# An adaLN attention and pooling block on 8 cores: h of two tiles made earlier, z of the first tile ahead of its fifth scores, a fold ahead of q, small constants packed

**Profiler page.** One profiled execution on the slowest core, in us unless ns is written; L12 is line 12 of the kernel. 1 busy time (PEld: TensorE's weight loads), 2 busy tenths in 40 slices (PEclk: granted clock), 3 DMA queues, 4 the chain that ended last, 5 costly groups with the idle time before them and its releaser, 6 DMA issues.

```text
span 643.4 us, 17608 instructions; the slowest of 8 cores (640.5 to 644.1 us)
## 1 busy us (share of the span) xinstructions
PE 605.4 (94%) x5861; PEld 347.3 (54%) x5960; DVE 497.1 (77%) x684; ACT 364.6 (57%) x662; POOL 228.1 (35%) x262
## 2 busy tenths in 40 slices
PE   5778799999999999999999999999999999999996
PEld 2234645655455555555555555555555555555553
DVE  2575247975878888888888888888888888888786
ACT  0226477675556555566666655655566555555572
POOL 3024453544333333333333333333333333333210
PEclk9999999999999999999999999999999999999999
DMA  8999998684534446564444455544344444344333
GB/s 229 315 224 278 193 248 284 94 174 122 163 109 133 134 137 134 141 133 138 129 138 140 130 119 141 141 136 143 103 135 121 140 133 134 106 100 100 100 92 131
DMA packets 97247, 96.36 MB, mean 150 GB/s; under 512 B 77444, under 2 KB 77956, under 8 KB 97032
## 3 DMA queue, kind: packets, MB, share of 16 engines
q1 hardware_dynamic: 90456, 72.69, 42.9%
q0 software_dynamic: 6704, 22.55, 13.2%
HBM read 67.69 MB, written 16.78 MB: 131 GB/s over the span
## 4 chain that ended last, share of the span: by engine, by line
PE 79%; DMA 9%; issue 3%; DVE 3%; POOL 2%; SPq 1%; ACT 1%; DVEq 0%; ACTq 0%; POOLq 0%
PE bank L508 33%; PE bank L662 16%; PE bank L524 8%; PE Sc L515 6%; PE O L635 6%; DMA sb_Wb<-w_in 4%; PE Sc L607 3%; PE bank L607 2%; DMA sb_shared<-w_ada 2%; DMA sb_shared<-w_uT 2%; DMA sb_xr<-norm_g 1%; PE bank L561 1%; POOL sb_rq L1483 1%; SPq L334 1%; DVE sb_shared L1233 1%
## 5 line engine op out<-in xcount | busy, mean ns | idle before, releaser
L508 PE MATMUL bank<-sb_Wb,sb_hT 128*128 128x512 bf16 x1055 | 249.4, 379 | 8.1 <-DMA sb_Wb<-w_in 4.1
L508 PEld LDWEIGHTS bank<-sb_Wb,sb_hT 128*128 128x128 bf16 x1096 | 100.6, 98 | 115.7 <-issue 7.1
L1039 ACT ACTIVATE sb_shared<-sb_shared 128x1024 bf16<-128x1024 f32 x96 | 102.6, 1069 | 56.8 <-DVE sb_shared L1233 56.4
L662 PE MATMUL bank<-sb_Wob,sb_late 128*128 128x512 bf16 x466 | 110.9, 379 | 2.8 <-DVE sb_qkn L1205 0.6
L1483 POOL TENSOR_TENSOR sb_rq<-sb_ssq,sb_mhalf 128x8 f32<-128x8 f32 x32 | 76.8, 2401 | 57.1 <-DVE sb_ssq L1182 57.1
L1499 POOL DMA_DIRECT2D out<-sb_xr x29 | 18.0, 620 | 175.5 <-DVE sb_xr L1275 175.5
L662 PEld LDWEIGHTS bank<-sb_Wob,sb_late 128*128 128x128 bf16 x496 | 45.7, 97 | 54.6 <-issue 1.7
L1268 DVE TENSOR_TENSOR sb_go<-bank,sb_gate 128x512 f32<-128x512 f32 x64 | 44.2, 690 | 34.9 <-PE bank L662 33.8
L1233 DVE TENSOR_TENSOR sb_shared<-bank,sb_biasT 128x1024 f32<-128x1024 f32 x53 | 64.4, 1215 | 0.3 <-PE bank L607 0.3
L1489 POOL TENSOR_TENSOR sb_rq<-sb_ssq,sb_mhalf 128x8 f32<-128x8 f32 x36 | 59.7, 1659 | 12.1 <-DVE sb_ssq L1188 12.1
L524 PEld LDWEIGHTS bank<-sb_hT,sb_Wb 128*128 128x128 bf16 x1024 | 59.5, 98 | 6.5
(11 more groups left out here) (108 smaller groups left out, 803.9 us busy)
## 6 DMA issues: line engine op xcount, KB each, us to landing
sb_xt<-xo SPq DMA_DIRECT2D x32, 512.0 KB, 4.0
sb_xr<-xo SPq DMA_DIRECT2D x32, 512.0 KB, 4.4
out<-sb_xr POOLq DMA_DIRECT2D x29, 512.0 KB, 3.0
sb_shared<-w_ada SPq DMA_DIRECT2D x17, 512.0 KB, 12.0
sb_Wb<-w_in POOLq DMA_DIRECT2D x10, 512.0 KB, 12.2
sb_xt<-xh SPq DMA_DIRECT2D x4, 512.0 KB, 14.2
sb_shared<-w_uT SPq DMA_DIRECT2D x4, 512.0 KB, 11.6
sb_Wob<-w_ada SPq DMA_DIRECT2D x4, 512.0 KB, 17.5
```

The costliest lines, as they stand in the source:

```text
L508: m = pe.matmul(bank[b][:, :], lhsT=hT_of(j)[:, kc, :], rhs=Wb[:, n, kc, :], start=(kc == 0), stop=(kc == 7))
L662: m = pe.matmul(bank[b][:, :], lhsT=yT[j % NYT][:, kc * 128:(kc + 1) * 128], rhs=Wob[:, kc, n * 512:(n + 1) * 512], start=(kc == 0), stop= ...
L1039: act.activation(out=p_of(j, u), in_=sbb[(biased(j, u) - 1) % 2], func=AF.Exp).then_inc(S["p_set"], 1)
```

**Old kernel.**

- time, median of 3: 646.43 us (645.39 to 747.44)
- profiled execution: 646.31 us, its span 643.4 us
- TensorE matmul busy: 605.4 us (94%)
- VectorE, ScalarE, GpSimd busy: 497.1, 364.6, 228.1 us (77, 57, 35%)
- chain that ended last: TensorE 79%, DMA 9%, VectorE 3%, GpSimd 2%, ScalarE 1%
- an exponential of 128x1024 (L1039): 1069 ns
- a scaling of h, 128x1024 (L1168): 1278 ns
- scores and pv step on the chain, in stage 5: 0.33 us, 0.35 us
- DMA: 97247 packets, 77444 of them under 512 B

**Reference program.**

```python
h = rms_norm(x, norm_g) * (1.0 + scale) + shift      # shift, scale, gate = split(c @ w_ada + b_ada)
q, k, v, u, z = split(h @ w_in)                      # 512, 512, 512, 512, 1024 columns
q, k = rms_norm(q, q_norm_g), rms_norm(k, k_norm_g)  # per head of 64, 8 heads
a_out = chunk_attention(q, k, v, rel_bias)           # chunk of 64 and 8 left chunks, clipped bias
p_out = multiscale_pool(u, w_pool, pool_scale)       # trailing means of 2, 4, 8, 16 minus the frame,
                                                     # then a linear map per group and a scale
y = concatenate([a_out, p_out]) * silu(z)
x = x + gate * (y @ w_out)
```

**Patch.** Six things are done. The small constants c, hv, gq2, gk2 and bcol come as one tensor `cols` with one load at the start (hv, gq2, gk2 and bcol had loads of their own behind the eighth piece of w_ada), and the four band matrices as one tensor `bands`; waits follow. The halo keys are turned into the two banks of `Sc` in turn. The last weighed piece of the shift sum is added in two halves, with a wait for each. Fold 4 stands ahead of the projection of q of tile 4. h of tile 6 is scaled and shifted on VectorE ahead of stage 5 (GpSimd shifted it in stage 5 before), h of tile 7 is scaled at the end of stage 5 and shifted on GpSimd there; x's statistics for tile 6 move ahead. In stage 5 z of tile 4 is projected before the fifth scores, the copy of q's turn stands ahead of the third exponential, and the first tanh of z ahead of the fifth. The core of the diff:

```diff
@@ -52,7 +52,7 @@
-ON_POOL = range(NHALO + 2, NHALO + 6)
+ON_POOL = range(NHALO + 3, NHALO + 6)
@@ -271,6 +259,9 @@
+        def halo_kT(j):
+            return S_bf[:, j % 2, 0:512]
+
         def hT_of(j):
@@ -360,11 +351,7 @@
                 staged(n, w_ada[n * 128:(n + 1) * 128, D:2 * D])
-            sp.dma_start(out=ident[:], in_=ident_d).then_inc(S["consts_in"], 16)
-            sp.dma_start(out=hv[:], in_=hv_d).then_inc(S["consts_in"], 16)
-            sp.dma_start(out=gq2[:], in_=gq2_d).then_inc(S["consts_in"], 16)
-            sp.dma_start(out=gk2[:], in_=gk2_d).then_inc(S["consts_in"], 16)
-            sp.dma_start(out=bcol[:], in_=bcol_d).then_inc(S["consts_in"], 16)
+            sp.dma_start(out=ident[:], in_=ident_d).then_inc(S["ident_in"], 16)
             load_x(0)
@@ -386,8 +373,7 @@
             sp.dma_start(out=biasT[:].rearrange("p a b -> p (a b)"), in_=biasT_d).then_inc(S["bias_in"], 16)
-            for dst, src in ((Ac0, Ac0_d), (Ap0, Ap0_d), (Ac, Ac_d), (Ap, Ap_d)):
-                sp.dma_start(out=dst[:], in_=src).then_inc(S["band_in"], 16)
+            sp.dma_start(out=bands[:], in_=bands_d).then_inc(S["band_in"], 16)
             sp.wait_ge(S["ng_set"], 1)
@@ -536,9 +522,9 @@
                 if j < NHALO:
-                    if j >= 1:
-                        pe.wait_ge(S["kT_set"], j)
-                    to = S_bf[:, 0, 0:512]
+                    if j >= 2:
+                        pe.wait_ge(S["kT_set"], j - 1)
+                    to = halo_kT(j)
                 else:
@@ -710,8 +696,8 @@
             def added(part):
-                pe.wait_ge(S["acc_added"], 3 * part + 3)
                 for i in range(2):
+                    pe.wait_ge(S["acc_added"], 3 * part + 3 + part * i)
                     pe.matmul(bank[2 * part + i][:, :], lhsT=ones[:], rhs=acc[:, part * D + i * 512:part * D + (i + 1) * 512], start=False, stop=True).then_inc(S["modsum"], 1)
@@ -770,8 +756,8 @@
             turn_k(NHALO)
+            fold_pool(4)
             proj(NHALO, 0, q_bank(NHALO), "q_mm", "qn_set", 1)
-            fold_pool(4)
             fold_pool(5)
@@ -796,9 +782,9 @@
             turn_h(a + 1, h_bank(a + 1))
+            proj(b, 4, z_bank(b, 0), "z0_mm", "z0_set", no(b))
             scores(b, 4)
             pv(b, 2)
-            proj(b, 4, z_bank(b, 0), "z0_mm", "z0_set", no(b))
             pv(b, 3)
@@ -1017,7 +1003,7 @@
                     act.wait_ge(S["s_mm"], unit(j - 2, 4))
-                act.activation(out=kT[:, j % NSLOT].rearrange("p a b -> p (a b)"), in_=S_bf[:, 0, 0:512] if j < NHALO else bank_bf[BKT][:, 0:512], func=AF.Copy).then_inc(S["kT_set"], 1)
+                act.activation(out=kT[:, j % NSLOT].rearrange("p a b -> p (a b)"), in_=halo_kT(j) if j < NHALO else bank_bf[BKT][:, 0:512], func=AF.Copy).then_inc(S["kT_set"], 1)
@@ -1090,15 +1076,15 @@
             copy_kT(NHALO)
+            stats(NHALO + 2)
+            cast_u(4)
             square_q(NHALO)
-            cast_u(4)
             cast_u(5)
...
             copy_qT(NHALO)
-            stats(NHALO + 2)
             copy_u(NHALO)
@@ -1112,12 +1098,14 @@
                     stats(s + 2)
+                if s == NHALO + 1:
+                    copy_qT(a)
                 expo(b, 2)
...
                     gate_half(0)
-                if not by_dma(a):
+                if not by_dma(a) and s > NHALO + 1:
                     copy_qT(a)
@@ -1129,7 +1117,7 @@
                 j = gated(s)[-1]
-                if s == NHALO + 3:
+                if s in (NHALO + 1, NHALO + 3):
                     tanh_z(j, 0)
@@ -1311,7 +1298,12 @@
             scale_h(1)
-            weigh(1, 2)
+            dve.wait_ge(S["stage_in%d" % BY_DVE[2]], 16 * 2)
+            dve.wait_ge(S["acc_added"], 5)
+            for i in range(2):
+                a = acc[:, D + i * 512:D + (i + 1) * 512]
+                kc = BY_DVE[2]
+                dve.scalar_tensor_tensor(out=a, in0=stage[kc][:, i * 512:(i + 1) * 512], scalar=c8[:, kc:kc + 1], in1=a, op0=ALU.mult, op1=ALU.add).then_inc(S["acc_added"], 1)
             dve.wait_ge(S["h_scaled"], 2)
@@ -1348,6 +1340,8 @@
             norm_q(NHALO)
+            scale_h(NHALO + 2)
+            shift_h(NHALO + 2)
@@ -1364,14 +1358,14 @@
                     sum_q(a)
-                if nxt is not None:
+                if nxt > NHALO + 3:
                     scale_h(nxt)
...
                 set_up(s, 1)
-                if nxt is not None and nxt not in ON_POOL:
+                if nxt > NHALO + 3 and nxt not in ON_POOL:
                     shift_h(nxt)
@@ -1403,6 +1397,10 @@
                 gate_z(gated(s)[-1], 0)
+                if s == NHALO + 1:
+                    scale_h(NHALO + 3)
+                    if NHALO + 3 not in ON_POOL:
+                        shift_h(NHALO + 3)
                 if outs:
@@ -1537,8 +1535,8 @@
             load_weights(5, ("z_in2", "z_in3"))
+            x_rstd(NHALO + 2)
             q_rstd(NHALO)
-            x_rstd(NHALO + 2)
             for s in range(NHALO + 1, STEADY):
@@ -1550,10 +1548,12 @@
                 set_up(s, 2)
-                if nxt in ON_POOL:
+                if nxt in ON_POOL and nxt > NHALO + 3:
                     shift_h(nxt)
...
                     x_rstd(s + 2)
+                if s == NHALO + 1:
+                    shift_h(NHALO + 3)
                 set_up(s, 3)
```

More of the change, by code:

```diff
@@ L63 @@
 SEMAPHORES = (
-    "c8_in", "rows_in", "consts_in", "wpl_in", "band_in", "bias_in",
+    "cols_in", "rows_in", "ident_in", "wpl_in", "band_in", "bias_in",
     "stage_in0", "stage_in1", "stage_in2", "stage_in3", "stage_in4", "stage_in5", "stage_in6", "stage_in7",
@@ L96, in build_program @@
     xh = din("xh", [NHALO * 128, D])
-    c8_d = din("c8", [128, 8])
-    hv_d = din("hv", [128, 1])
+    cols_d = din("cols", [128, 19])
     w_ada = din("w_ada", [D, 3 * D])
@@ L104, in build_program @@
     w_out = din("w_out", [D, D])
-    gq2_d = din("gq2", [128, 1])
-    gk2_d = din("gk2", [128, 1])
     biasT_d = din("biasT", [128, 3 * 1024])
-    bcol_d = din("bcol", [128, 8])
     wpl_d = din("wpl", [128, 512])
     pscale = din("pscale", [1, 512])
[L111 to L114, removed]
+    bands_d = din("bands", [128, 4 * 512], BF16)
     ident_d = din("ident", [128, 128], BF16)
@@ L124, in build_program @@
         biasT = sb("biasT", [128, 3, 1024], F32)
[L125 to L129, removed]
+        bands = sb("bands", [128, 4 * 512], BF16)
+        Ac0, Ap0, Ac, Ap = [bands[:, 512 * i:512 * (i + 1)] for i in range(4)]
         ident = sb("ident", [128, 128], BF16)
@@ L133, in build_program @@
         gate_row = sb("gate", [128, D], F32)
[L134 to L137, removed]
+        cols = sb("cols", [128, 19], F32)
+        c8, hv, gq2, gk2, bcol = cols[:, 0:8], cols[:, 8:9], cols[:, 9:10], cols[:, 10:11], cols[:, 11:19]
         G = sb("G", [128, 1], F32)
@@ L351, in load_xr @@
                 sp.dma_start(out=xr[i % XRR][:], in_=xo[i * 128:(i + 1) * 128, :]).then_inc(S["xr_in%d" % (i % XRR)], 16)
-            sp.dma_start(out=c8[:], in_=c8_d).then_inc(S["c8_in"], 16)
+            sp.dma_start(out=cols[:], in_=cols_d).then_inc(S["cols_in"], 16)
             for n in range(6):
@@ L551, in conv @@
                 if j == NHALO:
-                    pe.wait_ge(S["band_in"], 16 * 4)
+                    pe.wait_ge(S["band_in"], 16)
                 Acur, Aprv = (Ac0, Ap0) if j == NHALO else (Ac, Ap)
@@ L731, in _ @@
                 held[2 + i] = ("shift_set", i + 1)
-            pe.wait_ge(S["consts_in"], 16 * 5)
+            pe.wait_ge(S["ident_in"], 16)
             def key(j):
@@ L1064, in _ @@
             copy_hT(0)
-            act.wait_ge(S["consts_in"], 16 * 5)
+            act.wait_ge(S["cols_in"], 16)
             act.wait_ge(S["vones_set"], 1)
@@ L1291, in _ @@
             dve.memset(ones[:], 1.0).then_inc(S["ones_set"], 1)
-            dve.wait_ge(S["c8_in"], 16)
+            dve.wait_ge(S["cols_in"], 16)
             dve.wait_ge(S["ones_set"], 1)
@@ L1298, in _ @@
                 weigh(0, n)
-            dve.wait_ge(S["consts_in"], 16 * 5)
-            dve.scalar_tensor_tensor(out=G[:], in0=gq2[:], scalar=0.125, in1=gk2[:], op0=ALU.mult, op1=ALU.mult).then_inc(S["g_set"], 1)
+            dve.scalar_tensor_tensor(out=G[:], in0=gq2, scalar=0.125, in1=gk2, op0=ALU.mult, op1=ALU.mult).then_inc(S["g_set"], 1)
             weigh(1, 0)
@@ L1623 @@
     wpl = np.ascontiguousarray(f(w_pool)[0].transpose(1, 0, 2).reshape(128, 512))
+    bcol = np.broadcast_to(f(rel_bias)[0][:, 0], (128, 8))
     gq2 = np.ascontiguousarray(np.tile(f(q_norm_g)[0], 2).reshape(128, 1))
@@ L1628 @@
         "w_ada": f(w_ada)[0], "b_ada": f(b_ada).reshape(1, 3 * D), "norm_g": f(norm_g).reshape(1, D),
-        "w_in": np.ascontiguousarray(np.delete(f(w_in)[0].reshape(8, 128, 6, 512), 3, axis=2).transpose(1, 2, 0, 3).reshape(128, 5, 4096)), "w_out": f(w_out)[0], "gq2": gq2, "gk2": gk2, "biasT": biasT, "wpl": wpl,
```

(13 more changed lines are left out.)

**After the run.** The edit hardly moved the run time (-0.34%).

The changed kernel takes 644.43 us (median of 18, 642.89 to 705.58), the kernel before 647.05 us (median of 18, 644.20 to 747.44). The ratio is 0.9966, with a 95% interval of 0.9951 to 0.998: 2.2 us of 646.4 us, between 1.3 and 3.2 us. Executions in which one die ran at a lower clock are left out of the ratios.

The account below looks back on a forecast made before the run. The prediction took TensorE to bound the kernel from 74.7 us on. Its terms, 1.2 + 0.4 + 0.8 + 0.4 + 0.2 = 3.0 us off 646.4 us, gave 643.4 us, range 641.2 to 645.9 us.

Parts of the forecast that it names:

- What bounds: Whole kernel from 74.7 us on: TensorE is busy almost without a break, so only its waits and what comes before can shrink.
- Fold 4 ahead of q: Set-up, waits for q's weights: fold 4 needs nothing of q and runs in them, taking 1.17 us off the path.
- 0.4 us of clock: Set-up, q's matmuls after the wait: less idle time brings back part of 0.8 us lost at granted clock 0.83; 0.4 us.
- Packed constants: Set-up, DMA queues: four small loads no longer stand ahead of later weights, so q's weights land 0.8 us sooner.
- The early h and z ahead of the fifth scores: Stage 5: the 1.00 us wait for tile 6's h goes, z starts near 96.6 instead of 97.72 us; 0.4 us net.
- The tanh of z: Slower case: tanh, ahead of the fifth exponential, delays tile 4's last pv step and VectorE's later stages, weights no sooner; about 647.3 us.
- The 0.2 us for tile 7's turn: Tile 7's turn, which waited 1.30 us for VectorE's gating: scaling removed ahead of the bias add brings about 0.2 us.
- The finer waits of the modulation and the second halo bank: Set-up: both end before q's weights land, so they bring nothing.

**Why the prediction was right, and which steps were off.**

The forecast was 643.4 us, 3.0 us under 646.4 us; measured was 2.2 us (1.3 to 3.2). The direction and the stated range held; the range allowed a gain of anything from 0.5 to 5.2 us. The main cause of the gain is in the set-up: fold 4 runs while TensorE waits for q's weights, and without four small loads those weights land sooner. These two edits alone gave a ratio of 0.9963 (0.9947 to 0.9979), the whole change 0.9966. On the mean span (the mean over the eight cores, averaged over the executions) they gave 2.56 us together, and 0.83 us (packing) and 1.16 us (fold) each alone; the sum of the two, 1.99 us, has an interval that overlaps that of 2.56 us. The prediction counted 2.4 us for these two, and 0.6 us for the early h and z, of which the runs show next to nothing; that the total came out this near is owed to the set-up.

- **What bounds.** The prediction said that from the landing of q's weights on TensorE is busy without a break, so a shorter set-up passes through to the end. It does: in the kernel before tile 5's q projection began between 81.88 and 85.43 us in the eight cores, and each core needed 558.6 to 558.7 us from there to its end. In the changed kernel it began between 79.65 and 81.73 us, and seven cores needed 558.4 to 558.7 us, one 559.2 us. So between the two traces the set-up gave 2.8 us and all that stands behind it 0.1 to 0.2 us. It is not sure to pass through whole: with the packed constants and the fold alone the stretch behind took 558.6 to 560.4 us.
- **Fold 4 ahead of q, counted 1.2 us plus 0.4 us of clock.** Right in mechanism, too large. The 1.17 us for a fold came from the slowest core's row, in which four folds took 4.67 us, partly at half the clock. In the cores at the full clock they took 3.92 us, and three took 3.02 us: 0.90 us. So a part of the clock's cost was already in the 1.17 us and was counted again in the 0.4 us. Both together measured 1.16 us (0.54 to 1.80) when the fold was moved alone, and 0.83 us (0.46 to 1.29) on top of the packing, where 1.6 us was counted. That the fold keeps the clock up is not shown. In the kernel before, one core of eight ran at the lower level (1.2 instead of 2.4 GHz) for some us after waits of 1.19 + 2.19 us, and none did with the fold alone; but with packing and fold three of eight did. Over the profiled executions, without the run that stalled for a small load, it was 3 of 24 cores with the fold ahead of q and 10 of 32 without it, too few to tell. The Trainium skill, in "TensorE: Matmul & The Clock Gate", section "HAM oscillation — how this bites in real kernels", describes such a loss in another kernel: a wait for the DMA of the next operand lets the clock fall, and the next matmuls start slow. The traces agree in part: in the slowest core of the kernel before, the four matmuls behind such a wait took 1.86 us and the four ahead of it 1.02 us, but with the fold alone a core kept 1.02 us behind a wait of 2.75 us.
- **Packed constants, counted 0.8 us.** Right on the span. Alone they measured 0.83 us on the mean span (0.41 to 1.25) and a ratio of 0.9976 (0.9959 to 0.9994). Q's weights were issued 1.2 to 1.7 us sooner than in two kernels with the small loads on the same chip. The landing itself moved by more than the 0.8 us: the last matmuls of q, which wait for it, began at 73.7 us in the median core against 75.5 us in one of these two, in one execution each. With the four small loads kept but moved behind the halo tiles, what waits for the weights behind them came 1.1 us later than with the packing, so the cost is that of the loads in the queue and not only of SyncE's issuing. That run took 654.2 us against 650.1 us, because TensorE's first turn of h waited 13 to 15 us for the last small load; it shows the queue's part by what landed before that wait, and not by its time. The Trainium skill, "DMA: Bandwidth & Descriptors", section "Rules for kernel authors", says to coalesce many small transfers into one, because a small one is mostly overhead. The runs agree: the four loads, 5.5 KB in all, cost 1.1 us, in which the queues, at a mean of 248 GB/s over the first 70 us of that run, move about 270 KB (an estimate).
- **The early h and z ahead of the fifth scores, counted 0.4 + 0.2 us.** This step failed in size. Alone it measured 0.07 us (between 0.57 shorter and 0.44 longer), and the traces of the whole change show 0.18 us over two stages, between two cores at the full clock. The first half of the reasoning held: the wait of 1.00 us for h went, z then waited 1.19 us for ScalarE's copy of q, and z began 1.08 us sooner after tile 5's q projection. But from z's start to tile 6's q projection the stretch grew by 0.99 us (from 4.77 to 5.76 us), where 0.7 us was counted. The prediction left out the other side of the swap. The fifth scores now come behind z, so VectorE's bias add, the fifth exponential and with it the last pv step come later: VectorE waited 3.14 us for those scores, and 0.3 us of the 0.99 us stands right ahead of the last pv step. The tanh of z, which the prediction named as what could hold up that step, did not: ScalarE was idle for 0.32 us behind it, waiting for the bias add. The 0.2 us for tile 7's turn was 0.1 us (its wait went from 1.35 to 1.22 us in the two cores). The bias add ahead of the gating that this turn waits for did not come sooner: it began 11.13 us after tile 6's q projection before and 11.16 us after, now with 0.36 us of waiting for the fourth scores.
- **The finer waits of the modulation and the second halo bank, counted nothing.** The runs agree as far as they go: the kernel without them and without the early h gained as much as the whole change, and it issued q's weights at 60.8 us where a kernel with them and with the packing, on the same chip, issued them at 60.9 us. They were not run alone.

Still open: the exact shares. The change without its fold was 1.72 us shorter on the mean span (1.19 to 2.21), more than the packing alone (0.83, 0.41 to 1.25) on another chip; the two intervals barely meet. The traces put nothing of the difference behind the set-up, and do not say what else it is.

**What to carry to other kernels.**

Look for work that needs nothing of a late load and put it in front of the wait for it; take its price from a core at the full clock, not from the slowest core's row. Here, with the DMA queues busy throughout, four tiny loads cost everything behind them about 1 us (an estimate of a quarter of a microsecond each), and a tiny load issued late held up TensorE for 13 to 15 us, so pack them into one load at the start. Before counting a wait that disappears, name the next release that the same engine needs (here the bank under z), and follow the work that was moved back as well as the work that was moved forward.

**What the runs showed of the hardware that was not expected.**

- The eight cores of one execution differ by more than the change is worth. In the kernel before, the second half of q's weights arrived between 72.72 and 75.57 us, and the core with the low clock began tile 5 at 85.43 us where the first began at 81.88 us. The slowest core sets the time, so one low clock after one wait can hide a gain of 1 us. Four folds took 3.92 us at the full clock and up to 5.79 us behind such a wait (core 3 with the packing alone).
- The clock did not fall by the length of the wait alone. With the fold alone a core that waited 2.75 us kept the full clock, and with the packing alone a core that had waited 0.43 + 2.28 us lost it. Nor by the sum of two waits: with only h and z changed a core that had waited 0.92 + 2.31 us kept it.
- A load of 4 KB took 26.9 to 28.7 us to land in the eight cores when SyncE issued it behind the halo tiles, at 24 to 26 us, with GpSimd's weight loads issued while it was under way; issued some 14 us earlier, in the kernel before, it had taken 9.1 to 11.0 us. Why it took so much longer is not shown.
- With q earlier, z's second half of weights becomes the next thing waited for in some cores. With packing and fold, TensorE's timeline of core 7 shows it; the stage took 18.13 us there and 17.01 us in core 4 of the same execution, which did not wait:

```profile
96.13 1.72 PE L507 MATMUL bank<-sb_hT,sb_Wb 128*128 128x128 bf16 x28 [0.95 <-DMA sb_Wb<-w_in]
```
